# Layer 0 of a hybrid decoder step: token tile 0 mixed and routed ahead of the expert gather, tiles 1 and 2 inside it

### What does this kernel compute?

```python
D_MODEL = 1024; SEQ = 256; DEC_BATCH, DEC_SEQ = 8, 4      # 256 prompt tokens and 32 sample tokens
M_HEADS, M_DK, M_DV, M_PROJ = 8, 64, 128, 3088
P_HEADS, P_NKEYS, P_TOPK = 8, 128, 16                       # 128 experts for each token and layer

def mlstm_mixer(h, c0, n0, m0, w_in, b_i, b_f, head_norm, w_out):
    proj = h @ w_in                                         # q, k, v, o_gate, log_i, log_f
    def chunk_step(carry, xs):
        ...
        s = jnp.einsum('bthd,bshd->btsh', qc, kc) * w_d
        num = w_a[..., None] * jnp.einsum('bthd,bhde->bthe', qc, c_prev) + jnp.einsum('btsh,bshe->bthe', s, vc)
        ...
        c_new = decay[..., None, None] * c_prev + jnp.einsum('bsh,bshd,bshe->bhde', w_last, kc, vc)
        return (c_new, n_new, m_new), h_out
    ...
    y = (o_gate * hid).astype(h.dtype) @ w_out

def one_block(x):                                           # of peer_ffn
    q = (x @ w_q).reshape(blk, P_HEADS, P_QDIM)
    ...                                                     # scores with sub_keys, top 16 of 128, twice
    vals, ci = lax.top_k(cand, P_TOPK)
    ...
    gate = jax.nn.softmax(vals, axis=-1)
    u = u_tab[expert]
    v = v_tab[expert]
    act = jax.nn.gelu(jnp.einsum('nd,nhkd->nhk', x, u).astype(jnp.float32), approximate=False)
    return jnp.einsum('nhk,nhkd->nd', (gate * act).astype(v.dtype), v)

for layer in range(DEPTH):                                  # DEPTH = 2
    # layer 0: mlstm_mixer, layer 1: nsa_mixer (compressed, selected and window attention)
    xp = xp + yp
    xp = xp + peer_ffn(rmsnorm(xp, norm_ffn[layer]), ...)   # the same for xs
```

### Which lines change?

The stage that mixed all three tiles is gone. A stage `Opening` takes tile 0 alone through the norm, the projections, the 8 heads and their finish; `FirstRoute` then makes tile 0's output projection and routing, and the slots begin. A new side program `Others` does the same for tiles 1 and 2 between the slots, on beats 0 to about 190: norm and projections, gates, 8 heads of tile 2 and 8 of tile 1, output projection, norm, routing. It loads the input weights (6 blocks of 2 MB), the output weights (2 blocks) and the query weights (4 blocks) a second time, through a ring of two blocks. The side programs behind it begin later: the cached blocks at beat `ROUTE + 42` = 191 where it was 38, and so the first attention of layer 1 at beat 457 where it was 312. The clock now has 8/3 beats for every slot, where it had 2, and 3 from slot 20 to 56 and from slot 360 on. The copy of the window state to its output is issued by ScalarE in `Opening`. Semaphores are lent and cleared for reuse, buffers are laid into others, and `SHARES` is given anew for the new beats.

```diff
-BRISK = (20, 56)
...
 def first_beat(slot):
 
-    return 2 * slot + min(max(slot - BRISK[0], 0), BRISK[1] - BRISK[0]) + max(slot - DENSE, 0)
+    return 8 * slot // 3
...
+class Opening:
...
+    def run(self, nc, quarter_idx):
+        first = self.first
+        with Stage(nc, "o") as st:
+            self.build(st)
+            with nc.Block() as block:
+
+                @block.sync
+                def _(sp):
+                    self.sync(sp, first.w_out, first.w_out_in)
+                    first.sync(sp, self)
+
+                @block.gpsimd
+                def _(pool):
+                    self.pool(pool)
+
+                @block.tensor
+                def _(pe):
+                    self.pe(pe)
+                    first.keys_pe(pe, self)
+
+                @block.scalar
+                def _(act):
+                    self.act(act)
+                    first.keys_act(act)
+                    self.end.root(act, 0, P)
+
+                @block.vector
+                def _(dve):
+                    self.dve(dve, Chain(dve, self.vec), quarter_idx)
+
+    def sync(self, sp, w_out, w_out_in):
+        S, M, I = self.S, self.M, self.I
+        w_view = I["mlstm_w_in"][0].rearrange("(c p) n -> p c n", p=P)
+
+        def block(j):
+            col, n, _ = JOBS[j]
+            i = (j - 1) % 3
+            sp.dma_start(self.ring[i], w_view[:, :, col:col + n]).then_inc(self.w_in[i], 16)
+
+        sp.dma_start(M.x[:, 0, :], I["x_prompt"][0, 0:P]).then_inc(self.x0_in, 16)
+        sp.dma_start(self.gain, I["norm_mix"][0].partition_broadcast(P)).then_inc(self.gain_in, 16)
+        sp.dma_start(M.const[:], I["const"][:, HEAD_COLS:]).then_inc(self.const_in, 16)
+        col, n, _ = JOBS[0]
+        sp.dma_start(self.w_g, w_view[:, :, col:col + n]).then_inc(self.w_g_in, 16)
+        block(1)
+        block(2)
+        sp.dma_start(self.head_a, I["const"][:, 0:384]).then_inc(self.head_in, 16)
+        block(3)
+        sp.dma_start(self.pos, I["const"][:, HEAD_COLS - 136:HEAD_COLS]).then_inc(self.pos_in, 16)
+        sp.dma_start(M.x[:, 1, :], I["x_prompt"][0, P:2 * P]).then_inc(self.x1_in, 16)
+        sp.wait_ge(self.cleared, 1)
+        sp.dma_start(M.x[0:NDEC, 2, :], I["x_sample"].rearrange("b s d -> (b s) d")).then_inc(self.x1_in, 16)
+        sp.dma_start(self.hn, I["mlstm_head_norm"][0].partition_broadcast(P)).then_inc(self.hn_in, 16)
+        for j, outs in ((4, 5), (5, 9), (6, 10)):
+            sp.wait_ge(self.summed, outs)
+            block(j)
+        w_view = I["mlstm_w_out"][0].rearrange("(c p) n -> p c n", p=P)
+        for a in range(2):
+            sp.dma_start(w_out[:, a], w_view[:, :, a * WB:(a + 1) * WB]).then_inc(w_out_in, 16)
...
+        for q in range(1, 9):
+            j = 1 + (q - 1) // 4
+            k = (q - 1) % 4
+            pe.wait_ge(self.w_in[j - 1], 16)
+            if q >= 2:
+                pe.wait_ge(self.stored, max(1, q - 2))
+            for c in range(DC):
+                mm = pe.matmul(self.acc[(q + 1) % 3][:, 0:P], self.ring[j - 1][:, c, k * P:(k + 1) * P], self.h_T[:, c, :],
+                               start=(c == 0), stop=(c == DC - 1))
+            mm.then_inc(self.summed, 1)
...
+        for u in range(MH):
+            hp, hb = u // 2, 64 * (u % 2)
+            q = 11 + u // 4
+            if u % 4 == 0:
+                pe.wait_ge(self.w_in[(q - 7) % 3], 32)
+                pe.wait_ge(self.stored, q - 2)
+            for c in (2 * (u % 4), 2 * (u % 4) + 1):
+                mm = pe.matmul(self.acc[(q + 1) % 3], self.h_T[:, c, :], self.ring[(q - 7) % 3][:, c, :], start=(c == 0),
+                               stop=(c == DC - 1))
+            if u % 4 == 3:
+                mm.then_inc(self.summed, 1)
+            if u + 1 < MH:
+                scores(u + 1)
+            pe.wait_ge(self.probs, u + 1)
+            if u >= 2:
+                pe.wait_ge(self.joined, u - 1)
+            pe.matmul(self.ps_n[u % 2], self.PT[:, u % 2, :], self.v[:, u, :], start=True, stop=True)
+            pe.matmul(self.ps_c[u % 2][hb:hb + MDK], chain.kn[:, 0, u, :], self.v[:, u, :], start=True, stop=True
+                      ).then_inc(self.headed, 1)
+            if u == 2:
+                chain.biases(pe, 0, 1, self.ps_i, self.weighed)
...
+class Others:
+    GATES = 2
+    KEYS_AT, CHAIN_AT, CHAIN_DEC = 11, 15, 31
+    N_AT = 18
+    HEADS_AT = 69
+    PER = (3, 2)
+    END = HEADS_AT + 8 * 3 + 8 * 2
+    OUT = END + 6
+    NORM = OUT + 26
+    ROUTE = NORM + 8
+
...
+    def start_of(self, q):
+        return q if q < 2 else 2 + 2 * (q - 2) if q < 10 else self.N_AT + 6 * (q - 10)
+
+    def head_at(self, u):
+        return self.HEADS_AT + (3 * u if u < MH else 3 * MH + 2 * (u - MH))
+
+    def unit(self, u):
+        return (1, u) if u < MH else (0, u - MH)
...
+    def head(self, pe, u):
+        i, h = self.unit(u)
+        t, n = self.tile(i)
+        hp, hb = h // 2, 64 * (h % 2)
+        pe.wait_ge(self.probs, u + 1)
+        if u >= 2:
+            pe.wait_ge(self.joined, u if u == MH else u - 1)
+        ps = self.ps_n[u % 2]
+        pe.matmul(ps[0:n, 0:VW], self.PT[0:n, u % 2, 0:n], self.v[0:n, i, h, :], start=True, stop=True)
+        if i == 0:
+            pe.matmul(ps[0:n, VW:2 * VW], self.q_T[hb:hb + MDK, hp, 0:n], self.opening.C[hb:hb + MDK, hp, :],
+                      start=True, stop=True)
+            pe.wait_ge(self.chain.prep, 1)
+            mm = pe.matmul(self.ps_c(u, None)[hb:hb + MDK], self.chain.kn[0:n, i, h, :], self.v[0:n, i, h, :], start=True,
+                           stop=True)
+        else:
+            if u == 0:
+                pe.wait_ge(self.state_in, 16 * 16)
+            pe.wait_ge(self.qs_ready, h + 1)
+            for b4 in range(4):
+                pe.matmul(ps[0:n, VW:2 * VW], self.qs[:, h % 2, b4, :], self.state[:, b4, h, :], start=(b4 == 0),
+                          stop=(b4 == 3))
+            if u:
+                pe.wait_ge(self.joined, u)
+            for b4 in range(4):
+                mm = pe.matmul(self.ps_c(u, b4), self.kws[h % 2][:, 2 * b4:2 * b4 + 2, :].rearrange("p b k -> p (b k)"),
+                               self.v[0:n, i, h, :], start=True, stop=True)
+        mm.then_inc(self.headed, 1)
...
+    def pe(self, pe, at):
+        first, chain, S = self.first, self.chain, self.S
+        todo = []
+        for q, (kind, i) in enumerate(self.outs()):
+            span = 1 if q < 2 else 2 if q < 10 else 6
+            for c in range(DC):
+                todo.append((self.start_of(q) + span * c // DC, "p", q, c))
+        for beat in range(0, self.HEADS_AT - 3):
+            yield from at(beat)
+            for b, _, q, c in todo:
+                if b == beat:
+                    self.project(pe, q, c)
+            if beat in (self.KEYS_AT, self.KEYS_AT + 2):
+                if beat == self.KEYS_AT:
+                    pe.wait_ge(self.stored, 6)
+                    pe.wait_ge(first.ranks.sc_copied, NJ)
+                    pe.wait_ge(self.const_in, 32)
+                chain.turn(pe, (beat - self.KEYS_AT) // 2)
+            for i, b in enumerate((self.CHAIN_AT, self.CHAIN_DEC)):
+                if b <= beat < b + 14 and (beat - b) % 2 == 0:
+                    chain.product(pe, i, (beat - b) // 2)
+        for beat in range(self.HEADS_AT - 3, self.END + 1):
+            yield from at(beat)
+            for u in range(2 * MH):
+                i, h = self.unit(u)
+                b = self.head_at(u)
+                if beat == b - 3 and h in (0, 4):
+                    chain.biases(pe, i, h // 4, self.ps_i, self.weighed)
+            for u in range(2 * MH):
+                if beat == self.head_at(u) - 2:
+                    self.scores(pe, u)
+            for u in range(2 * MH):
+                if beat == self.head_at(u):
+                    self.head(pe, u)
...
+    def sync(self, sp):
+        I, O, S, first = self.I, self.S.O, self.S, self.first
+        w_view = I["mlstm_w_in"][0].rearrange("(c p) n -> p c n", p=P)
+
+        def block(j):
+            col, n, _ = JOBS[j]
+            sp.dma_start(self.ring[(j - 1) % 2], w_view[:, :, col:col + n]).then_inc(self.w_in[(j - 1) % 2], 16)
+
+        col, n, _ = JOBS[0]
+        sp.dma_start(self.w_g, w_view[:, :, col:col + n]).then_inc(self.w_g_in, 16)
+        sp.dma_start(self.const_k, I["const"][:, 1088:1128]).then_inc(self.const_in, 16)
+        sp.wait_ge(first.projected, 3)
+        block(1)
+        sp.wait_ge(first.projected, 4)
+        block(2)
+        sp.dma_start(self.const_b, I["const"][:, 0:1088]).then_inc(self.const_in, 16)
+        sp.wait_ge(S.h_ready, 1)
+        sp.dma_start(self.hn, I["mlstm_head_norm"][0].partition_broadcast(P)).then_inc(self.hn_in, 16)
+        for j, outs in ((3, 6), (4, 10), (5, 12), (6, 14)):
+            sp.wait_ge(self.summed, outs)
+            block(j)
...
+        w_out = I["mlstm_w_out"][0].rearrange("(c p) n -> p c n", p=P)
+        sp.wait_ge(self.out_done, 16 * 20)
```

(195 more changed lines are left out.)

1556 lines of the change are left out of this document (916 added, 640 removed).

### What did one profiled run look like?

One profiled execution on the slowest core, in us unless ns is written; L12 is line 12 of the kernel. 1 busy time (PEld: TensorE's weight loads), 2 busy tenths in 40 slices (PEclk: granted clock), 3 DMA queues, 4 the chain that ended last, 5 costly groups with the idle time before them and its releaser, 6 DMA issues. The chain is left out here.

```text
span 2478.3 us, 22621 instructions
## 1 busy us (share of the span) xinstructions
PE 1947.5 (79%) x6982; PEld 965.8 (39%) x6982; DVE 1454.4 (59%) x3329; ACT 735.0 (30%) x1752; POOL 1445.7 (58%) x1285
## 2 busy tenths in 40 slices
PE   5999798599878676887878768976878777759766
PEld 4435467344434232554522244553223333313311
DVE  1024357678565653487676366849447777764753
ACT  1111112488656311241112124412123333302211
POOL 2021006667877776578577576754557666457674
PEclk9985699799989798799899878987888999969889
DMA  6232507999999999989999999998889999889897
GB/s 202 102 118 97 187 21 269 377 354 363 360 411 412 401 402 392 344 298 403 355 407 407 387 399 333 333 402 311 302 320 403 364 365 385 345 321 402 301 372 277
DMA packets 253936, 805.63 MB, mean 325 GB/s; under 512 B 41780, under 2 KB 46392, under 8 KB 244344
## 3 DMA queue, kind: packets, MB, share of 16 engines
q0 software_dynamic: 176496, 673.82, 71.3%
q1 hardware_dynamic: 77176, 130.37, 14.7%
q10 hardware_dynamic: 144, 0.00, 0.0%
HBM read 798.37 MB, written 14.04 MB: 328 GB/s over the span
## 5 line engine op out<-in xcount | busy, mean ns | idle before, releaser
L3235 PE MATMUL g_acc<-g_vrow,g_diag 128*128 128x512 f32 (+1 forms) x1524 | 817.0, 673 | 221.6 <-DMA g_vrow<-in_peer_v_dram,f_idx 131.0
L3089 POOL DMA_INDIRECT f_u<-in_peer_u_dram,f_idx x576 | 652.0, 1132 | 455.5 <-DVE g_dot L3176 159.9
L3105 POOL DMA_INDIRECT g_vrow<-in_peer_v_dram,f_idx x576 | 680.6, 1182 | 343.8 <-issue 146.6
L3176 DVE CUSTOM_DVE_ANT_0 f_u<-f_u,f_h 128x1024 f32<-128x1024 f32 x576 | 692.6, 1220 | 216.7 <-DMA f_u<-in_peer_u_dram,f_idx 169.4
L3235 PEld LDWEIGHTS g_acc<-g_vrow,g_diag 128*128 128x128 f32 (+1 forms) x1524 | 279.7, 198 | 673.6 <-issue 520.5
L3149 DVE SCALAR_TENSOR_TENSOR x<-g_vrow,g_w,x 128x1024 f32<-128x1024 f32 x195 | 249.8, 1281 | 90.8 <-DMA g_vrow<-in_peer_v_dram,f_idx 82.6
L3201 ACT ACTIVATE g_diag<-const,g_w 128x128 f32<-128x128 f32 (+1 forms) x381 | 132.1, 379 | 177.3 <-DVE g_w L3132 171.6
L1241 PE MATMUL g_side<-g_slab 128*128 128x512 f32 (+3 forms) x288 | 124.1, 570 | 47.9 <-DMA g_slab<-in_nsa_w_in_dram 47.3
L1101 PE MATMUL g_side<-g_slab 128*128 128x512 f32 x256 | 136.4, 616 | 4.8 <-ACT g_cmp_v L1156 2.8
L2246 PE MATMUL g_side<-g_cmp_kT,g_q_blk 128*32 128x512 f32 x160 | 87.7, 632 | 42.9 <-DVE g_cmp_kT L2377 28.9
L1139 ACT ACTIVATE g_slab<-g_more 64x256 f32<-64x256 f32 x256 | 96.7, 378 | 63.1 <-PE g_more L1090 60.1
(11 more groups left out here) (409 smaller groups left out, 2384.5 us busy)
## 6 DMA issues: line engine op xcount, KB each, us to landing
g_slab<-in_nsa_w_in_dram SPq DMA_DIRECT2D x15, 2048.0 KB, 30.3
g_slab<-in_peer_w_q_dram SPq DMA_DIRECT2D x14, 2048.0 KB, 22.8
mp_w<-in_mlstm_w_in_dram SPq DMA_DIRECT2D x6, 2048.0 KB, 9.9
g_slab<-in_nsa_w_out_dram SPq DMA_DIRECT2D x6, 2048.0 KB, 33.1
f_u<-in_peer_u_dram,f_idx POOLq DMA_INDIRECT x576, 8.5
g_vrow<-in_peer_v_dram,f_idx POOLq DMA_INDIRECT x576, 8.2
g_slab<-in_state_win_kv_dram SPq DMA_DIRECT2D x8, 1024.0 KB, 8.7
out_win_s_dram<-in_state_win_kv_dram SPq DMA_DIRECT2D x1, 8128.0 KB
```

The costliest lines, as they stand in the source:

```text
L3089: pool.indirect_dma_start(u[:, i % RU, :], None, u_table, bass.IndirectOffsetOnAxis(ap=idx[:, col:col + 1], axis=0), element_offset=layer ...
L3105: pool.indirect_dma_start(vrow[:, i % RV, :], None, v_table, bass.IndirectOffsetOnAxis(ap=idx[:, col:col + 1], axis=0), element_offset=lay ...
L3176: dve.tensor_tensor_reduce(row, row, h[:, t, :], 1.0, 0.0, ALU.mult, ALU.add, dot[:, g % 2, k:k + 1]).then_inc(dotted, 1)
L3235: mm = pe.matmul(acc[0:n, a, :], diag[:, q % (2 * GRP), 0:n], vrow[:, i % RV, a * 512:a * 512 + 512], start=first and on_pe[i] == on_pe[GR ...
```

### How fast was the old version?

| what | value |
|---|---|
| time, median of 3 runs | 2486.61 us |
| profiled execution, span | 2478.3 us |
| start of the first u gather | 365.92 us |
| PE busy (share of the span) | 1947.5 us (79%) |
| DVE busy | 1454.4 us (59%) |
| POOL busy | 1445.7 us (58%) |
| ACT busy | 735.0 us (30%) |
| DMA moved | 805.63 MB, mean 325 GB/s |

### What did the forecast say?

The kernel was taken as bound by the recurrent layer's dependent work until the first gather, then by nearly full DMA engines. The terms -160 + 66 + 30 = -64 gave 2422 us, range 2350 to 2500.

### Faster or slower?

The kernel needs nearly the same time, 0.33% less.

The kernel after the change takes 2478.69 us, the median of 20 runs (2466.62 to 2494.44), beside 2487.32 us before in 20 runs (2475.53 to 2499.58). The ratio is 0.9967, 95% interval 0.9952 to 0.9983: 8.6 us faster (0.3%), where 64 were forecast.

The account below looks back on a forecast made before the run.

Parts of the forecast that it names:

- The head start: Opening before the gather: first u gather at about 205 us instead of 365.92, 160 us earlier.
- the 75 forecast: Opening, counted beside the weight loads and the tail of the heads: norm, routing and ranking take about 75 us.
- The second load of the weights: Tiles 1 and 2, beside the gather: twelve 2 MB blocks loaded again, about 25 MB, cost 66 us at 375 GB/s.
- The stalls of tiles 1 and 2 inside the gather: Engines wait for weights through the two-block ring, and 16 heads are squeezed into 15 slots: 30 us.
- The layer 1 sequence: Layer 1's attention starts 145 beats later, behind about 33 more finished slots; its chains eat a few us more.
- The way to the other side: Layer 1's sequence, not DMA, sets the end and is delayed past today's start: about 2510 us; slower given chance 0.17.

### Why was the prediction wrong?

**The main cause.** The gather won a head start of 201.4 us (first u gather at 164.53 us, 365.92 before) and gave back 141 us in its first 171 slots, up to the attention of layer 1 (738.4 us against 597.0), and 54 us in the rest. The largest part that the runs show is the 16 heads of tiles 1 and 2, dependent chains of small instructions woven into the slots, which set the pace there in place of the DMA engines. With them left out, the kernel took 2411.2 us, 68 less than the 2478.7 with them. The second part is the new clock of the side programs: the kernel before the change, given only the 8/3 beats for each slot and the choice of slots folded on VectorE that goes with them, took 2526.2 us, 38 more than the 2487.8 beside it.

**The head start: right in mechanism, too small.** The forecast had the first gather at about 205 us, 160 earlier. It came at 165, 201 earlier. The estimate took ten weight loads one after another, at 9.9 us each from issue to landing, ahead of the last heads. But these loads overlap each other, and the later ones come in beside the heads: TensorE's last product of a head of tile 0 was done by 84 us, and what follows it took 81 us, near the 75 forecast. From 50 to 150 us the opening reached 252 GB/s and a DMA share of 0.67, where it had been 90 GB/s and 0.25.

**The second load of the weights: the term most over-sized.** The forecast charged 66 us for 25 MB more, at the rate of a full DMA. The trace has 27 MB more, but with these loads cut to one eighth (22 MB less) the kernel took 2470.4 us, 8 us less. Such a price holds only where the queue is what one waits for; here the heads' stretch left it idle for 38% of 135 us. With the heads gone the same cut was worth 20 us (2411.2 to 2391.6 us). The page "DMA: Bandwidth & Descriptors" of the Trainium skill (section "Where 436 GB/s comes from") puts the limit of HBM traffic for one core at about 358 GB/s, and its section "Bandwidth" gives that as the share of each of two cores that stream at once. Here one core runs, and slices of the profile before reach 412 GB/s, so the trace does not show 358 as a ceiling.

**The stalls of tiles 1 and 2 inside the gather: named, but put at 30 us, and this is the step that failed first.** The forecast expected waits for weights and "16 heads squeezed into 15 slots". The heads alone cost 59 us of the gather's progress (738.4 to 679.0 us for the first 171 slots). From 270 to 405 us the DMA share was 0.62, and 16 dot products went by where 28 did without the heads; GpSimd waited 68.7 of these 135 us for dot products, since the ring of u rows was full. A part of it is waits for loads around the heads: 16 us for the stored states ahead of them, and 25.3 us for the output weights behind them, which was 10.8 without the heads.

The kernel before gave a hint of that price: its 24 heads stood in an opening with a DMA share of 0.32. But the heads did not even keep their length. These are the state updates of the 8 heads of tile 2 on VectorE, before and then after the change (count, durations in ns, first and last start in us):

```profile
L797 DVE SCALAR_TENSOR_TENSOR mx_state<-mx_state,mx_dec,mr_ps_c x32: 347/349/351, 231.6 to 266.3; 128x129 f32<-128x129 f32 x32
...
L2992 DVE SCALAR_TENSOR_TENSOR g_slab<-g_slab,g_tiny,g_side x28: 329/349/351, 307.0 to 368.9; 128x129 f32<-128x129 f32 x28
L2992 DVE SCALAR_TENSOR_TENSOR g_slab<-g_slab,g_tiny,g_more x4: 348/348/349, 314.9 to 369.3; 128x129 f32<-128x129 f32 x4
```

They took 34.7 us before and 62.3 us after, some 4.8 and 8.7 us from one head to the next. TensorE's clock is not what made the difference, as it was near its lower level of 1.2 GHz in both. The windows around these heads, before and then after (length, busy time of PE, PEld, DVE, ACT and POOL, granted clock, DMA share, GB/s):

```profile
226.00:270.00 44.00, 38.06 (x160) 27.18 (x160) 22.10 (x63) 6.88 (x17) 3.32 (x3) 0.50 0.19 44
...
306.00:370.00 64.00, 44.22 (x163) 26.87 (x162) 39.45 (x105) 11.13 (x25) 18.30 (x16) 0.53 0.41 131
```

Before, TensorE was busy for 38 of 44 us; after, for 44 of 64, because each head waited for VectorE's weighting, which stood behind the last head's update and the slots' own work. How much of that is the order of the steps and how much the slots between them was not tried.

The clock does set the length of a product: eight of them took 1.93 us at 336 us, where the granted clock was 0.50, and 1.07 us in a moment at the higher level of 2.4 GHz:

```profile
330.06 1.07 PE L2758 MATMUL g_more<-g_slab 128*32 128x129 f32 x8
...
330.00:332.00 2.00, 2.00 (x18) 1.75 (x16) 0.32 (x1) 0.00 (x0) 1.02 (x1) 1.00 0.68 184
336.00:338.00 2.00, 2.00 (x10) 1.26 (x9) 1.93 (x6) 0.00 (x0) 1.69 (x2) 0.50 0.34 53
```

The Trainium skill, page "TensorE: Matmul & The Clock Gate", section "Part 1: The HAM clock gate", has the engine at 1.2 GHz when idle and at 2.4 GHz when busy. The trace shows both levels, 1.00 from 225 to 275 us under the dense projections and 0.52 from 300 to 375 us in the heads. TensorE was not idle in the heads, though: it was busy for 52 of these 75 us.

**The rest of tiles 1 and 2 was not priced.** With the heads left out and the loads thinned, slots 1 to 171 still took 655.2 us, where the kernel before with the new clock and the same late start of layer 1 took 598.7. The 56 us between them are the norm, projections, gate chains, output projection and the part of the routing that the kernel before had ahead of the gather; 50 of them fall before slot 64. The forecast put this work at nothing beside a DMA-bound gather. Which part of it costs most was not tried.

**The layer 1 sequence: "a few us more" was about 40, for another reason.** The forecast saw that layer 1 starts 145 beats later, behind about 33 more finished slots. It did not price the faster clock that makes this possible: from slot 56 to slot 360 the side programs had 2 beats for each slot and now have 8/3. Where a side step is bound by its chain, as the eight attention steps of tile 1 (83 to 91 us) are, fewer slots go by beside it: 19 instead of 26. At the 3.2 us a slot of the kernel before, 19 slots would take 61 us, so I estimate 27 to 30 us lost there; where the rest is lost was not read. The later start itself added nothing clear of noise: with the new clock, the kernel before took 2531.7 us with the late start and 2526.2 without, ratios of 1.0162 and 1.0165. The clock and the shares that go with it were changed together in both, so their parts are not separated; the products folded on VectorE numbered 182 to 208 in all four kernels.

**The sum.** It was -160 + 66 + 30, and a few for the sequence. In the profiled executions it was -201 for the start; in the first 171 slots +59 for the heads (738.4 to 679.0 us), +24 for the second load once the heads are gone (679.0 to 655.2), +56 for the other work of tiles 1 and 2 (655.2 to 598.7) and +2 for the new schedule (598.7 to 597.0); and +54 for the rest of the gather. Together that is -6, as the last slot shows (2437.3 against 2443.1 us), beside 8.6 measured without the profile. The split between heads and loads depends on which is taken away first: with the heads in place the loads were worth 1 us of these slots. The direction was right, by 0.3%, and the size was not. The errors partly cancel: the start and the loads came out better than forecast by some 83 us together, the rest worse by some 140. The way to the other side that the forecast named, a delay of layer 1's sequence, was not what cost the time: moved alone it did nothing, and the clock did.

### What carries over to other kernels?

Before moving a latency-bound stage under a bandwidth-bound one, measure its length where it stands and expect it to be longer there (8.7 us a head in place of 4.8 here); the bandwidth-bound work advances beside it only by as many steps as are interleaved with each link. Extra bytes can cost little while such a chain runs, and more once it is gone (8 us and 20 us here, for 22 MB). When work is woven by a clock, its ratio is a price of its own: test it alone, on the kernel before, with nothing else moved.

### What was not expected of the hardware?

Eight products of TensorE of the same shape took 1.07 us at 330 us and 1.93 us at 336 us, inside one stage. In the heads the granted clock was 0.52 for 75 us although TensorE was busy for 52 of them, and in the same heads before the change it was 0.50 for 44 us with TensorE busy for 38. And 22 MB of loads, some 60 us at 375 GB/s, changed the time by 8 us.
